# Four gate tiles computed in sparse attention instead of in the merge

### Which function is being tuned?

```python
u = _rms_norm(h, g[2])
p_rw, p_ml, p_dsa, p_gate = _split(u @ w_in[l], (RW_COLS, ML_COLS, DSA_COLS, GATE_COLS))
y_rw = _rwkv7_mixer(p_rw, ...)
y_ml = _mlstm_mixer(p_ml, ...)
y_dsa = _dsa_mixer(p_dsa, ...)          # indexer scores, top 128 keys of each query, softmax, values
branches = jnp.stack([y_rw, y_ml, y_dsa], axis=2)
proj = jnp.einsum("btgc,gcd->btgd", branches, w_branch[l])
gates = jax.nn.sigmoid(p_gate.reshape(bsz, t_len, N_BRANCH, d))
mixed = jnp.sum(gates * proj, axis=2) @ w_out[l]
h = h + _rms_norm(mixed, g[3])
```

### What does the change do?

Of the merge's 16 gate tiles, the first four (columns of the second branch, m = 0 to 3) are computed elsewhere. Sparse attention now computes gate tiles 0 to 3 besides its 16, mLSTM computes gate tiles 4 to 11, and the merge gate tiles 12 to 23. The blocks in sparse attention are given out anew: 24 in each of the five query tiles instead of 28 in each of the first four and none in the last, and 8 more in each of three changes of query tile, between the index products. The buffers are arranged so that the four early results fit: sparse attention's inputs lie in `gates`, and the early gates take the place of the mLSTM's values (`vg`). In the last query tile the transposed probabilities of the meta tokens go to bank 5 instead of bank 6, with a wait for the values there.

```diff
+EARLY = 4
 # phase_merge
-        def phase_merge(gates, y_of, mh, ml, ring, l, gain, cut, st):
+        def phase_merge(gates, vg, y_of, mh, ml, ring, l, gain, cut, st):
+            made = lambda s, m: (s - 1) * KD + m - EARLY
             units = [("b", 0, m, 0) for m in range(KD)]
             for s in (1, 2):
                 for m in range(KD):
-                    units += [("g", s, m, 0), ("g", s, m, 4), ("b", s, m, 0)]
+                    if made(s, m) >= 0:
+                        units += [("g", s, m, 0), ("g", s, m, 4)]
+                    units += [("b", s, m, 0)]
...
                         if u < KD:
                             nc.scalar.activation(gates[:, u, cut.t0:T], gates[:, u, cut.t0:T], ACT.Sigmoid).then_inc(S("first_gate"), 1)
+                        elif u < KD + EARLY:
+                            x = vg[:, u - KD, cut.t0:T]
+                            nc.scalar.activation(x, x, ACT.Sigmoid).then_inc(S("first_gate"), 1)
...
-                            v.wait_ge(act_evac, n + 1)
-                            tt(cut.of(part[:, q % 2]), branch_ps(q), cut.of(gt[:, n % 4]), ALU.mult
+                            if n >= 0:
+                                v.wait_ge(act_evac, n + 1)
+                            else:
+                                v.wait_ge(S("first_gate"), KD + m + 1)
+                            factor = gt[:, n % 4] if n >= 0 else vg[:, m]
+                            tt(cut.of(part[:, q % 2]), branch_ps(q), cut.of(factor), ALU.mult
 # phase_dsa
-            put = lambda act, t, ps: nc.scalar.activation(halves(pj_ml[:, t]), ps, ACT.Copy)
+            put = lambda act, t, ps: nc.scalar.activation(
+                halves(of_ml[t] if t < 16 else pj[Q0 + t - 16]), ps, ACT.Copy)
-                          [((0, RW_COLS + P * t, P),) for t in range(16)], put, (6,))
+                          [((0, RW_COLS + P * t, P),) for t in range(16)] +
+                          [((0, C_GATE + P * t, P),) for t in range(EARLY)], put, (6,))
...
+            TURN = (0, 8, 8, 8, 0)
             TWO, THREE = ((2, 2), (2, 2)), ((1, 2), (1, 2), (1, 1))
-            PER_STEP = (TWO + THREE + TWO + TWO + THREE + TWO + TWO) * 2 + ((0, 0),) * H
+            PER_STEP = (THREE + THREE + TWO) * NQ
...
-                return PS[0:N_META, 6, 0:P] if j == NQ - 1 else PS[0:N_META, 4, 3 * P:4 * P]
+                return PS[0:N_META, 5, P:2 * P] if j == NQ - 1 else PS[0:N_META, 4, 3 * P:4 * P]
...
-                        if hd == 0 and j == NQ - 1:
-                            pe.wait_ge(S("d_out"), dense.tiles)
-                        for m in range(j + 1):
+                        for m in list(range(1, j + 1)) + [0]:
+                            if m == 0 and j == NQ - 1:
+                                pe.wait_ge(S("y"), e // 2)
...
-                            if j == 0:
-                                dense.blocks(pe, START[2])
-                            for hd in range(4, H):
-                                index(j, hd)
+                            dense.blocks(pe, TURN[j] // 2 if j else START[2])
+                            index(j, 4)
+                            index(j, 5)
+                            dense.blocks(pe, TURN[j] // 2)
+                            index(j, 6)
+                            index(j, 7)
...
 # ScalarE, after the relus of a change of query tile
+                            if j:
+                                dense.after(act, given_after[j * H - 1] + TURN[j])
...
 # VectorE, before the scores of the next query tile
+                            if j:
+                                dense.lows(v, dense.RING + given_after[j * H - 1] // dense.UK)
                             scores(j + 1)
 # phase_mlstm
-                          [((0, C_GATE + P * t, P),) for t in range(KD)], put, ...
+                          [((0, C_GATE + P * (EARLY + t), P),) for t in range(KD)], put, ...
-                                                       pj[:, MV + m, t0:t0 + n], ident[:])
+                                                       vg[:, m, t0:t0 + n], ident[:])
```

More of the change, by code:

```diff
@@ L728, in phase_merge @@
             branch_ps = lambda q: PS[:, 4 + 2 * (q % 2):4 + 2 * (q % 2) + cut.a, 0:cut.n]
-            NG = 2 * KD
+            NG = 2 * KD - EARLY
             done = S("unit_done")
@@ L763, in y_high, with gate @@
                             nc.scalar.activation(yh[:, k, cut.t0:T], y_of[s][:, k, cut.t0:T], ACT.Copy).then_inc(S("y_high"), 1)
-                    def gate(n):
-                        act.wait_ge(done, at_unit["g", 1 + n // KD, n % KD, 4] + 1)
+                    def gate(s, m):
+                        n = made(s, m)
+                        act.wait_ge(done, at_unit["g", s, m, 4] + 1)
                         if n >= 4:
-                            act.wait_ge(S("multiplied"), KD + n - 3)
+                            act.wait_ge(S("multiplied"), s * KD + m - 3)
                         nc.scalar.activation(cut.of(gt[:, n % 4]), gate_ps(n), ACT.Sigmoid).then_inc(act_evac, 1)
@@ L780, in _ @@
                         if kind == "g" and k0:
-                            gate((s - 1) * KD + m)
+                            gate(s, m)
                         if kind == "b" and m == KD - 1 and s < 2:
@@ L791, in _ @@
                             pe.wait_ge(S("split"), u - R + 1)
-                        n, q = (s - 1) * KD + m, s * KD + m
+                        n, q = made(s, m), s * KD + m
                         if kind == "g":
@@ L940, in put @@
                 n = P if t < 9 else 80
-                return nc.scalar.activation(halves(pj_dsa[0:n, t]), ps[0:n], ACT.Copy)
+                return nc.scalar.activation(halves(pj_dsa[t][0:n]), ps[0:n], ACT.Copy)
             columns = [((0, P * t, P),) for t in ORDER] + [((0, C_DSA + P * t, P),) for t in range(9)] + [
@@ L945, in phase_rwkv @@
             dense = Dense(early, w_in[ds(l, 1)].rearrange("a (k p) n -> p (a k) n", p=P), columns, put, (4, 6), True)
-            small = pj_dsa[:, 9]
+            small = pj_dsa[9]
             slot = lambda i: PS[:, 2 * (i % 2):2 * (i % 2) + 2, 0:H2]
@@ L1634, in after, with phase_dsa @@
                     self.split += 1
-        def phase_dsa(pj, tok, pj_ml, y_of, l, st):
+        def phase_dsa(pj, tok, of_ml, y_of, l, st):
             H = 8
@@ L1653, in phase_dsa @@
             flat = lambda b: PS[:, b:b + 2].rearrange("p a n -> p (a n)")
-            ckv = pj[:, CKV]
+            ckv = pj[CKV]
             NQ = len(QT)
-            put = lambda act, t, ps: nc.scalar.activation(halves(pj_ml[:, t]), ps, ACT.Copy)
+            put = lambda act, t, ps: nc.scalar.activation(
+                halves(of_ml[t] if t < 16 else pj[Q0 + t - 16]), ps, ACT.Copy)
             dense = Dense(st, w_in[ds(l, 1)].rearrange("a (k p) n -> p (a k) n", p=P),
-                          [((0, RW_COLS + P * t, P),) for t in range(16)], put, (6,))
+                          [((0, RW_COLS + P * t, P),) for t in range(16)] +
+                          [((0, C_GATE + P * t, P),) for t in range(EARLY)], put, (6,))
             START = (8, 4, 4)
+            TURN = (0, 8, 8, 8, 0)
             TWO, THREE = ((2, 2), (2, 2)), ((1, 2), (1, 2), (1, 1))
-            PER_STEP = (TWO + THREE + TWO + TWO + THREE + TWO + TWO) * 2 + ((0, 0),) * H
+            PER_STEP = (THREE + THREE + TWO) * NQ
             share = lambda e: PER_STEP[e]
-            given_after = [sum(START) + sum(sum(share(i)) for i in range(e + 1)) for e in range(NQ * H)]
-            assert given_after[-1] == 16 * KD
+            given_after = [sum(START) + sum(TURN[0:e // H + 1]) + sum(sum(share(i)) for i in range(e + 1))
+                           for e in range(NQ * H)]
+            assert given_after[-1] == dense.tiles * KD
             def spans(nk):
@@ L1703, in index @@
                         for k0, k1 in spans(t0 + n):
-                            last = nc.tensor.matmul(flat(2 * q)[0:n, k0:k1], pj[b:b + 64, QI + hd // 2, t0:t0 + n],
-                                                    pj[b:b + 64, KI, k0:k1], start=True, stop=True)
+                            last = nc.tensor.matmul(flat(2 * q)[0:n, k0:k1], pj[QI + hd // 2][b:b + 64, t0:t0 + n],
+                                                    pj[KI][b:b + 64, k0:k1], start=True, stop=True)
                         last.then_inc(S("index"), 1)
@@ L1716, in logits @@
                             last = nc.tensor.matmul(flat(2 * q)[0:n, k0:k1], qlat[:, hd, t0:t0 + n],
-                                                    pj[:, CKV, k0:k1], start=True, stop=True)
+                                                    pj[CKV][:, k0:k1], start=True, stop=True)
                         last.then_inc(S("logits"), 1)
@@ L1762, in _ @@
                             last = nc.tensor.matmul(PS[:, 2 * m + a, 0:H2], wuk[b:b + 64, hd // 2],
-                                                    pj[b:b + 64, Q0 + hd // 2, a * H2:(a + 1) * H2],
```

(31 more changed lines are left out.)

### Where does the old version spend its time?

One profiled execution on the slowest core, in us unless ns is written; L12 is line 12 of the kernel. 1 busy time (PEld: TensorE's weight loads), 2 busy tenths in 40 slices (PEclk: granted clock), 3 DMA queues, 4 the chain that ended last, 5 costly groups with the idle time before them and its releaser, 6 DMA issues. The chain is left out here.

```text
span 3586.4 us, 74703 instructions
## 1 busy us (share of the span) xinstructions
PE 3428.6 (96%) x30266; PEld 3101.0 (86%) x30266; DVE 1527.1 (43%) x2694; ACT 1187.2 (33%) x2257; POOL 1221.6 (34%) x912
## 2 busy tenths in 40 slices
PE   8999999998989999999999999999989899999998
PEld 8999999777768999999999999987767677878886
DVE  5331234445776344332053313344557763453312
ACT  3222352112554334222232223521235533342222
POOL 4444335210002343544434443342100114534442
PEclk9999999998999999999999999999989999999999
DMA  3332222001111332332223332220021113323332
GB/s 96 91 91 87 73 65 59 3 3 51 45 30 36 80 92 66 94 91 87 81 80 91 91 90 63 73 50 3 3 54 42 38 28 91 95 73 94 94 93 72
DMA packets 464412, 236.59 MB, mean 66 GB/s; under 512 B 20862, under 2 KB 462476, under 8 KB 464156
## 3 DMA queue, kind: packets, MB, share of 16 engines
q1 hardware_dynamic: 464156, 232.92, 23.1%
HBM read 230.50 MB, written 2.10 MB: 65 GB/s over the span
## 5 line engine op out<-in xcount | busy, mean ns | idle before, releaser
L558 POOL TENSOR_TENSOR W_low<-W,W_high 128x512 fp32r<-128x512 f32 (+1 forms) x544 | 720.4, 1325 | 879.5 <-ACT W_high L631 878.8
L153 PE MATMUL PS<-u_high,W_high 128*128 128x264 f32 (+1 forms) x3040 | 934.5, 307 | 11.4 <-DVE u_low L421 8.0
L154 PE MATMUL PS<-u_low,W_high 128*128 128x264 f32 (+1 forms) x3040 | 925.2, 304 | 0.0
L155 PE MATMUL PS<-u_high,W_low 128*128 128x264 f32 (+1 forms) x3040 | 924.7, 304 | 0.0
L631 ACT ACTIVATE W_high<-W 128x512 fp32r<-128x512 f32 (+1 forms) x544 | 335.6, 619 | 990.8 <-PE PS L155 953.4
L153 PEld LDWEIGHTS PS<-u_high,W_high 128*128 128x128 f32 x3040 | 575.1, 189 | 42.7 <-DVE u_low L421 10.4
L154 PEld LDWEIGHTS PS<-u_low,W_high 128*128 128x128 f32 x3040 | 575.3, 189 | 25.4
L155 PEld LDWEIGHTS PS<-u_high,W_low 128*128 128x128 f32 x3040 | 573.1, 189 | 24.1
L153 PE MATMUL PS<-u_high,dW_high 128*128 128x264 f32 (+1 forms) x1280 | 387.8, 303 | 9.9 <-ACT pj_ml L1656 3.9
L154 PE MATMUL PS<-hidden_low,W_high 128*128 128x264 f32 (+1 forms) x1232 | 369.9, 300 | 0.0
L155 PE MATMUL PS<-hidden_high,W_low 128*128 128x264 f32 (+1 forms) x1232 | 368.9, 299 | 0.0
(11 more groups left out here) (362 smaller groups left out, 5481.4 us busy)
## 6 DMA issues: line engine op xcount, KB each, us to landing
W<-in_ffn_w_in SPq DMA_DIRECT2D x352, 256.0 KB, 3.0
W<-in_ffn_w_out SPq DMA_DIRECT2D x160, 256.0 KB, 2.8
dW<-in_w_in SPq DMA_DIRECT2D x156, 256.0 KB, 2.9
W<-in_w_in SPq DMA_DIRECT2D x96, 256.0 KB, 3.0
W<-in_w_branch SPq DMA_DIRECT2D x48, 256.0 KB, 3.0
W<-in_w_out SPq DMA_DIRECT2D x32, 256.0 KB, 3.0
W<-in_ffn_w_out SPq DMA_DIRECT2D x32, 128.0 KB, 2.2
xt<-in_x SPq DMA_DIRECT2D x4, 512.0 KB, 4.5
```

Of the source, the lines that this page charges most:

```text
L153: nc.tensor.matmul(dst, wh, xh, start=first, stop=False)
L154: nc.tensor.matmul(dst, wh, xl, start=False, stop=False)
L155: return nc.tensor.matmul(dst, wl, xh, start=False, stop=final)
L558: g.tensor_tensor(WL[:, r, 0:nk], W[:, r, 0:nk], WH[:, r, 0:nk].bitcast(F32), ALU.subtract).then_inc(S("split"), 1)
```

### What were the times without the change?

| | before |
|---|---|
| median of 3 executions | 3597.56 us |
| profiled execution: its time / its span | 3588.09 us / 3586.4 us |
| TensorE matmul busy | 3428.6 us (96%) |
| TensorE weight load busy | 3101.0 us (86%) |
| VectorE busy | 1527.1 us (43%) |
| ScalarE busy | 1187.2 us (33%) |
| GpSimd busy | 1221.6 us (34%) |
| mean granted TensorE clock | 0.975 of full speed |

### Faster or slower?

Change in run time: +0.44%.

The changed kernel takes 3604.79 us (median of 20 executions) where the kernel before takes 3589.42 us beside it on the same chip: ratio 1.0044, 95% interval 1.0034 to 1.0053. It is about 15 us slower.

The account below looks back on a forecast made before the run. The prediction took TensorE to set the pace; per layer -23 + 17.5 (sparse attention) + 2.8 - 1.5 = -4.2 us, rounded to -5, so -10 over both layers: 3587.5 us, range 3573 to 3601.

Parts of the forecast that it names:

- TensorE sets the pace, a block takes 0.72 us, no product is saved: Where the change acts: fp32 matmuls start 0.12 us apart, a block costs 0.72 us, and no product is saved.
- The merge gives back 23 us per layer, less 2.8 us for a new wait: Merge: removing four gate tiles (32 blocks) saves 23 us per layer; the first ml branch product's wait costs 2.8 us.
- The last query tile takes 24 blocks for 9 us: Last query tile, before without blocks: 8 us of room, so 24 blocks (17 us) add only 9 us.
- The changes of query tile fill 1.5 us, 16 fewer blocks in the steps give 10 us back, each change loses another us: Three changes: 24 blocks cost 17 us, fill 1.5; first four tiles' steps return 10 of 11.5 us; each change loses about 1 us.
- VectorE as full as TensorE in query tile 4: Fourth query tile: VectorE 13.94 against TensorE 14.32 of 15 us busy, so only 10 of 11.5 us were counted back.
- The way to the other side: VectorE paces query tile 4, turn blocks fully delay scoring: sparse attention +25 us per layer, kernel 3606 us; slower given 0.11.
- A denser last tile spares clock at its end, 1.5 us: End of the last query tile, granted clock 0.91: denser work may spare part of the clock loss, 1.5 us per layer.

### Why was the prediction wrong?

The prediction said 3587.5 us, some 10 us faster than 3597.56; the change cost 15 us. The main cause is how the blocks of query tiles 2 to 4 are given out. A query tile goes through eight steps, one per head, and eight of its 32 blocks now stand ahead of them, at its change, between the index products that feed the next tile's scores. They delay the scores, and with them the first transposition of probabilities (the first turn), by 4.3 to 5.9 us per tile, so that they cost in full. The steps that were thinned for them get no shorter: TensorE waits longer in the three tiles (18.5 and 18.8 us idle instead of 11.0 and 12.2), and its granted clock falls, most of all in the second layer. With the 24 blocks per layer put back from the changes into the steps, and nothing else changed, the kernel takes 0.9999 of the time before instead of 1.0044, sparse attention falls from 249.1 and 250.9 us to 239.1 us in both layers, and the idle time in the three tiles to 9.6 and 9.5 us. The second cause is a wait that the change opens in the merge, worth 4.6 us in the first layer and 3.0 in the second, as putting two of the merge's units ahead of it shows. (The forecast was reckoned from 3597.56 us; beside the changed kernel the one before took 3589.42.)

- **TensorE sets the pace, a block takes 0.72 us, no product is saved.** Right as a price of the work: its busy time moved by 4 us in 3429. But it was used as if TensorE were always the last to be ready, which in query tiles 2 to 4 it isn't.
- **The merge gives back 23 us per layer, less 2.8 us for a new wait.** The saving was right. The wait was foreseen to the tenth, 2.79 us, and by the right chain: ScalarE's weight copy, sigmoid and high part start at 1235.06, 1235.59 and 1236.13 us, VectorE's low part at 1236.79 and the matmul at 1237.75. It was not foreseen that the clock can fall behind it: in the first layer the matmuls there start 0.22 us apart instead of 0.12, for about 1.4 us of loss. Net 18.5 and 19.4 us came back where 20.2 were forecast.
- **The last query tile takes 24 blocks for 9 us.** Nearly right: it grew by 11.2 us, so it swallowed 6 us of the 17, not 8. TensorE's idle time in that tile fell from 6.8 to 1.1 us, and that is what was filled.
- **The changes of query tile fill 1.5 us, 16 fewer blocks in the steps give 10 us back, each change loses another us: +8.5 us for tiles 1 to 4.** This is the step that failed; they grew by 14.5 and 17.9 us. Its price of the changes was right: up to the first turn tiles 2 to 4 grew by 15.7 and 17.0 us, where 17 - 1.5 + 3, less 2.2 us for the three blocks taken from there, makes 16.3. The term that was wrong is the 10 us given back by the steps. Apart from those three blocks it promises 7.8 us. Tile 1 gave 2.0 and 1.6 us; the steps of tiles 2 to 4 gave nothing: behind the first turn they have three blocks fewer each, 2.2 us, and together took 0.8 and 2.5 us more. And nothing was said of the granted clock in them. In the second layer it went from 0.91, 1.00 and 1.00 to 0.92, 0.93 and 0.94, in the first from 0.91, 0.93 and 1.00 to 0.92, 0.93 and 0.97.
- **VectorE as full as TensorE in query tile 4.** The row was read, and only a small deduction made from it. With half the key selection left out in both kernels that tile grew by 4.1 us, 2.9 of them for its four blocks, and not by 5.8 and 7.5; so VectorE's load is a part of it. Tile 3 grew by 5.4 us all the same.
- **The way to the other side** (VectorE sets the pace and the blocks at the changes delay the scoring; 3606 us) gave nearly the time that was measured, in part by luck: it stood 8.4 us above 3597.56, and the kernel lost 15.4. Its 25 us for sparse attention are close to the 25.7 and 29.2 measured. Its mechanism is half right: the scoring is delayed, with VectorE waiting 2.85 and 2.63 us for relus at the change to tile 4 and its last score ending 14.0 us after the tile's start instead of 8.5, and the blocks at the changes cost in full. That VectorE's amount of work is what limits the steps holds for part of tile 4 only.
- **A denser last tile spares clock at its end, 1.5 us.** Not seen: the clock at the end of the last tile is 1.00 now, but mLSTM takes +0.6 and -1.0 us.

How the loss in the steps comes about is shown in part. Only the order of the steps was changed (two steps of four blocks first, with the blocks at the changes left in place), and in the profiled execution the same matmuls of tiles 2 to 4 ran at a clock of 1.00 throughout; sparse attention was 5.7 and 7.5 us shorter, and the kernel took 1.0010 of the time before. That is the part that goes through the clock and the spacing of the work. TensorE's idle time in the three tiles did not shrink in that kernel (20.2 us in the second layer), and from the first turn on they gave back 3.8 of the 8.6 us taken from them, so the clock is not all of it. The Trainium skill ("TensorE: Matmul & The Clock Gate", section "What's actually happening") says that the gate sets the clock by how busy TensorE has been recently, at one of two rates. The two distances between starts here, 0.12 and 0.22 us, agree with two rates. Which of the shorter runs of blocks tips it was not isolated, and stays open; so does how the remaining 4.3 us per layer, between the reordered kernel and the one without blocks at the changes, divide between delayed scoring and waits in the steps.

### What carries over to other kernels?

Filler work is not free where it stands in front of what another engine is waiting for: put it behind the products that feed the next engine, in places where TensorE waits on the chain, and count the saving at the place it is taken from as zero until that place is shown to be limited by TensorE. The gain of taking work out of a stage with two nearly equal engines, and the loss of putting it elsewhere, are not the same number. And when units are removed from a full stretch, look at what they had covered; here putting two units ahead of the wait won it back, with the clock behind it where that had fallen.

### What did the runs show of the hardware?

A wait of TensorE of 2.79 us in an otherwise full stretch of the merge was followed by 2.9 us at the lower of the two clock levels (1.2 instead of 2.4 GHz: starts 0.22 us apart instead of 0.12). The same wait in the second layer, 2.76 us, was followed by 6.3 us at a clock of 1.00. A wait of 1.33 us was followed by matmuls 0.22 us apart in one kernel and by none in another with the same matmuls in a different order. So the length of the last wait alone does not tell whether the clock falls, and query tiles 2 to 4, with TensorE 86 to 89% busy, went from a clock between 0.92 and 0.94 to 1.00 by giving out the same work in another order, in the profiled execution.
